# Two layers of a hybrid diffusion trunk: the layer loop written out, and the modulation of a layer made inside feed-forward blocks, two steps to a block

## The chip, the cores and the metric

One core of a Trainium2 chip. The metric is device time in microseconds of one execution of the kernel, the median over runs. Engines: TensorE (PE in the rows; PEld is its weight load), VectorE (DVE), ScalarE (ACT), GpSimd (POOL) and SyncE (SP), which issues nearly all loads. Each takes its instructions in the order of its own program and waits at semaphores.

## What is computed

Two layers; 128 context tokens and 512 latent tokens (640 columns) of width 1024 go through both together, each stream with its own modulation:

```
m = silu(cond) @ mod_w + mod_b        # 1024 -> 9216: three (shift, scale, gate)
x += 0.5 * g1 * ffn1(rms(x) * norm * (1 + sc1) + sh1)
x += gm * W_out [attention | conv | delta net | fourier](rms(x) * norm * (1 + scm) + shm)
x += 0.5 * g2 * ffn2(rms(x) * norm * (1 + sc2) + sh2)
ffn(h) = (silu(h @ w1) * (h @ w3)) @ w2      # 1024 -> 2816 -> 1024
```

One RMS norm ends it. Everything is float32; the large products are made from two rounded parts of each operand (`hh` + `hl`, `uh` + `ul`), three products for one.

## The kernel before, in words

The program of each engine is written out by hand, with semaphores between them; all loop over the two layers (`Fori(0, DEPTH)`).

**Feed-forward** (`feed_forward`, on PE lines 544 to 600). The 2816 inner columns go in 11 blocks of 256. In a block i TensorE makes `up(i, 0)` and `up(i, 1)`, each 128 columns of w1 (w = 0, to PSUM pair 0) and of w3 (w = 1, pair 1), 48 + 48 products of 320 columns; then `down(i - 1)`, the previous block's share of the output, 96 products. Block 0 is made with the normalisation. For each half ScalarE makes the SiLU (L987); VectorE multiplies it with the w3 product (`gated`, L1282); ScalarE makes the rounded part (L989); VectorE the rest (L1288), and for every output chunk adds gate times product to x (`residual`, L1262). Weights come into three raw buffers of 1 MB each, for w1, w3 and w2 (SP, L314); ScalarE rounds them (`hi_part`, L945), VectorE makes the rest (`lo_part`, L1214) and frees the raw buffer. In ScalarE's order (`chunk`, L984) the rounding of the next block's w1 and w3 stands behind the first half's L989 and ahead of the second half's SiLU.

**Modulation**. A step makes 512 of the 9216 values: SP loads two 1 MB pieces of mod_w into the two buffers `mraw` (`load_mod`, L322), each after the row products that used it before (`mod_free`); TensorE multiplies the two condition columns with them (`modulation_rows`, L531; each buffer is freed after its eight products); ScalarE copies the rows from PSUM (`modulation`, L970); TensorE turns them into columns (`modulation_cols`, L541; shown as L495); VectorE adds the bias (L1229). `modulation_ready` (L1233) makes the factors of a norm out of them and halves the gate of a feed-forward. A layer has 18 steps: six ahead of its first feed-forward (`MOD_AHEAD`), ten in that one's blocks 1 to 10, and two (`MOD_LATE`) ahead of its second. In a block the row products stand between `up(i, 0)` and `up(i, 1)`, the column products between `up(i, 1)` and `down(i - 1)`; `down` waits for VectorE's addition ahead of its second chunk, since the columns lie in a PSUM bank that it uses.

**SP's order** in a block of the first feed-forward (lines 345 to 349): w1 and w3 of block i, the two loads of the block's modulation step, w2 of block i.

**A norm** (`squares`, `sums`, `square_sums`, `roots`, `inverse_roots`, `norm`): ScalarE squares, GpSimd sums, TensorE adds over partitions (L515 to L523, shown as L495), ScalarE takes roots (L956), VectorE reciprocals (L1222), then VectorE (L1244, L1252) and ScalarE (L962) make the normalised chunks. `hi_first` and `lo_first` convert a feed-forward's first weights ahead of it.

**Start**: tables and x are loaded, x is transposed, the condition's SiLU is made after that, then the square sums, then the layer loop.

Of the kernel before, what the change touches and what calls it, by code (L numbers as in the profile page):

```python
# [35 lines left out]
MOD_LATE = 2  # L36
MOD_AHEAD = MOD_STEPS - (NB_FF - 1) - MOD_LATE
# [17 lines left out]
T_ID, T_ONE, T_MASK, T_NEG, T_TRI, T_SUM, T_BC, T_ROT = 0, 128, 256, 256 + 2 * LEVELS * 128, 0, 0, 0, 0  # L55
# [4 lines left out]
T_SC = T_ROT + 128  # L60
T_SEL = T_SC + 2
T_ALL = T_SEL + 2

# [8 lines left out]
def un_ff2(u):  # L72
    return 15 if u == 3 else 16
# [6 lines left out]
OUT_BLOCKS = (1, 1, 2)  # L80

# [15 lines left out]
def build(nc, a, tables, mixer_tables, outs):  # L97
    with ExitStack() as ctx:
# [27 lines left out]
        vcol = at("vcol", 128)[:]  # L126
# [3 lines left out]
        modT = at("modT", MODC * 2)[:].rearrange("p (c s) -> p c s", s=2)  # L130
# [52 lines left out]
        mrow = PTt[:, 12 * T + 4096:12 * T + 4608].rearrange("p (m n) -> p m n", m=2)  # L183
# [26 lines left out]
        mod_rows = ps_all[:, 4 * 512:6 * 512].rearrange("p (m n) -> p m n", m=2)[:, :, 0:BLK]  # L210
        mod_cols = bank(7, 8)
# [16 lines left out]
        tables_in, x_in, vec_in, out_done, st_in = S("tables_in"), S("x_in"), S("vec_in"), S("out_done"), S("st_in")  # L228
# [3 lines left out]
        vecT_done, x_ready = ev("vecT_done", 1), S("x_ready")  # L232
        mod_full = [S(f"mod_full{m}") for m in range(2)]
        mod_free = [ev(f"mod_free{m}", MOD_STEPS, 1) for m in range(2)]
        mrow_ready, mcol_done, mcol_used = ev("mrow_ready", MOD_STEPS), ev("mcol_done", MOD_STEPS, 1), ev("mcol_used", MOD_STEPS, 1)
# [65 lines left out]
        def _(sp):  # L301
            sp.dma_start(tb, tables).then_inc(tables_in, 16)
            sp.dma_start(xrow[:, 0, :], a["x_prompt"][0]).then_inc(x_in, 16)
            sp.dma_start(xrow[:, 1:NT, :], a["x_sample"][0].rearrange("(t p) n -> p t n", p=P)).then_inc(x_in, 16)
# [17 lines left out]
            def load_mod(l, m, use, block):  # L322

                sp.wait_ge(mod_free[m].sem, mod_free[m].at(l, use))
                v = a["mod_w"][bass.ds(l, 1)].rearrange("o (k p) n -> (o p) k n", p=P)
                sp.dma_start(mraw[m], v[:, :, bass.ds(block * BLK, BLK)]).then_inc(mod_full[m], 16)
# [10 lines left out]
            with sp.Fori(0, DEPTH) as l:  # L337
                def w(name):
                    return a[name][bass.ds(l, 1)].rearrange("o k n -> (o k) n")
                load_up(l, 0, w("ffn1_w1"), w("ffn1_w3"), RAW_FF1)  # L340
# [3 lines left out]
                load_down(l, 0, w("ffn1_w2"), RAW_FF1)  # L344
                with sp.Fori(1, NB_FF) as i:
                    load_up(l, i, w("ffn1_w1"), w("ffn1_w3"), RAW_FF1)
                    for m in range(2):
                        load_mod(l, m, i + (MOD_AHEAD - 1), 2 * i + (2 * (MOD_AHEAD - 1) + m))
                    load_down(l, i, w("ffn1_w2"), RAW_FF1)
# [22 lines left out]
                for n in range(MOD_STEPS - MOD_LATE, MOD_STEPS):  # L372
                    for m in range(2):
                        load_mod(l, m, n, 2 * n + m)
                load_down(l, 0, w("ffn2_w2"), RAW_FF2)
                with sp.Fori(1, NB_FF) as i:
                    load_up(l, i, w("ffn2_w1"), w("ffn2_w3"), RAW_FF2)
                    load_down(l, i, w("ffn2_w2"), RAW_FF2)
# [11 lines left out]
        def _(pool):  # L390
            pool.memset(vrow, 0.0)
            pool.drain().then_inc(vec_zero, 1)
# [14 lines left out]
            pool.wait_ge(cond_ready, 1)  # L407
            with pool.Fori(0, DEPTH) as l:
                one = bass.ds(l, 1)

                def vec(row, n, src):
                    pool.dma_start(vrow[row:row + n, :], src).then_inc(vec_in, 16)

                vecT_done_prev = l * 1 + 1
                pool.wait_ge(cond_ready, vecT_done_prev)
                vec(V_MODB, MODC, a["mod_b"][one].rearrange("o (k p) -> (o k) p", p=P))
                for n, name in enumerate(("norm_ffn1", "norm_mix", "norm_ffn2")):
                    vec(V_NORM + 8 * n, 8, a[name][one].rearrange("o (k p) -> (o k) p", p=P))
                vec(V_CONVB, 6, a["conv_b_w"][one].rearrange("o j (k p) -> (o j k) p", p=P))
                vec(V_CONVC, 18, a["conv_c_w"][one].rearrange("o j (k p) -> (o j k) p", p=P))  # L420
                for v, name in ((V_QN, "q_norm"), (V_KN, "k_norm"), (V_DN, "delta_norm")):
                    for g in range(2):
                        pool.dma_start(vrow[v:v + 1, g * HEAD:(g + 1) * HEAD], a[name][one]).then_inc(vec_in, 16)

                sums(l, 0)
# [63 lines left out]
            sums(DEPTH, 0)  # L489
# [3 lines left out]
        def _(pe):  # L493
# [31 lines left out]
            def modulation_rows(l, n):  # L525

                for m in range(2):
                    pe.wait_ge(mod_full[m], l * (16 * MOD_STEPS) + 16 * (n + 1))
                    for k in range(KC):
                        g = 32 * (k % 4)  # L530
                        mm = pe.matmul(mod_rows[g:g + 32, m, :], condP[:, k, :], mraw[m][:, k, :],  # L531
# [3 lines left out]
            def modulation_cols(l, n):  # L535
# [3 lines left out]
                for m in range(2):  # L539
                    for c in range(2):  # L540
                        mm = fp32(mod_cols[:, 4 * m + 2 * c:4 * m + 2 * c + 2], mrow[:, m, c * P:(c + 1) * P], tcol(T_SEL, 2))  # L541
                mm.then_inc(mcol_done.sem, 1)

            def feed_forward(l, f):
# [4 lines left out]
                def up(i, c):  # L549
                    for w in range(2):  # L550
                        u = 2 * w + c
# [18 lines left out]
                def down(i, n=None):  # L570
# [5 lines left out]
                    for o in range(KC):  # L576
                        if o == 1 and n is not None:
                            pe.wait_ge(mcol_used.sem, mcol_used.at(l, n + 1))
# [25 lines left out]
            pe.wait_ge(x_in, 32)  # L604
            n = 0
            for t in range(NT):
                for q in range(2):
# [7 lines left out]
            pe.wait_ge(st_in, 48)  # L615
            pe.transpose(bank(4, 128), vrow, ident).then_inc(cond_done, 1)
            pe.wait_ge(cond_ready, 1)
            for u in range(6):
                pe.sem_inc(unit_done[u].sem, 1)
            pe.wait_ge(xt_used, 10)  # L620
            square_sums(0, 0)

            with pe.Fori(0, DEPTH) as l:

                pe.wait_ge(vec_in, 16 * 12 * (l + 1))
                pe.wait_ge(acc_used.sem, acc_used.at(l, 0))
                pe.transpose(bank(6, 128), vrow, ident).then_inc(vecT_done.sem, 1)

                with pe.Fori(0, MOD_AHEAD) as i:
                    modulation_rows(l, i)  # L630
                    modulation_cols(l, i)
# [55 lines left out]
                def fourier_tokens(c):  # L687
# [7 lines left out]
                    mm.then_inc(f2_done.sem, 1)  # L695
                pe.wait_ge(proj_done.sem, proj_done.at(l, 1))
# [1025 lines left out]
```

## Time and profile before

| | us |
|---|---|
| median of 3 runs | 3558.47 (3553.93 to 3562.05) |
| profiled execution, first to last instruction | 3559.9 |
| TensorE busy in it | 3252.2 (91%) |
| VectorE, ScalarE, GpSimd busy | 1512.8, 876.7, 294.5 |
| mean granted TensorE clock | 0.914 of 2.4 GHz |
| moved by DMA | 258.77 MB |

The profiled execution's span is the only time that the profile gives for it. A stage's share of TensorE and its granted clock say whether that stage ends when TensorE does; a time in brackets in a row is how long the engine stood before it, and who released it.

### The profile page before, as it was taken

To read this page: it belongs to the slowest core of one execution; us is meant where nothing else is said; L and a number is where in the kernel's file an instruction comes from. 1 tells how busy PE (TensorE), PEld (TensorE's weight loads), DVE (VectorE), ACT (ScalarE), POOL (GpSimd) and SP (SyncE) were. 2 spreads that over 40 slices of the span, in tenths; PEclk is the share of its full clock that TensorE was granted. 3 is DMA by queue.
4 is the path that set the end of the run, shared out by engine and by line. 5 is a ranking of instruction groups with operands and counts; after the bars stand their busy time and mean duration, and the time that the engine had idled before them with its cause. 6 is when DMAs were issued, how large, how long until landed. Compare 5 with 4: busy or idle time off the path is not lost.

```text
span 3559.9 us, 54453 instructions
## 1 busy us (share of the span) xinstructions
PE 3252.2 (91%) x21815; PEld 3035.6 (85%) x21815; DVE 1512.8 (42%) x2402; ACT 876.7 (25%) x1254; POOL 294.5 (8%) x253
## 2 busy tenths in 40 slices
PE   4999998987799989999979999989878999899997
PEld 2899998974588789999959999989547888799997
DVE  1444445233445444444333444351444554444444
ACT  2312222232322322121122222132233323222121
POOL 1000001000224210000010000010003331000001
PEclk6999999996688899999979999999877879899998
DMA  6333331220000032222253333212100001222221
GB/s 223 112 118 118 118 118 59 72 68 3 2 2 0 12 108 71 71 71 71 95 178 118 118 118 118 94 48 63 56 1 4 0 0 60 95 71 71 71 71 42
DMA packets 218173, 258.77 MB, mean 73 GB/s; under 512 B 11804, under 2 KB 204420, under 8 KB 217696
## 3 DMA queue, kind: packets, MB, share of 16 engines
q1 hardware_dynamic: 215648, 250.56, 21.4%
q0 software_dynamic: 2432, 6.96, 0.6%
q8 instruction: 60, 0.98, 0.1%
q14 instruction: 33, 0.27, 0.0%
HBM read 254.34 MB, written 3.15 MB: 72 GB/s over the span
## 4 chain that ended last, share of the span: by engine, by line
issue 65%; PE 26%; DVE 3%; POOLq 2%; POOL 1%; DMA 1%; DVEq 1%; ACT 0%; SPq 0%; ACTq 0%
PE ps L495 15%; PE ps L508 8%; POOLq L406 2%; POOL dB L473 1%; PE ps L846 1%; PE ps L742 1%; DMA ub<-mixer_tables 0%; DVE ast L1445 0%; DVE pexp L1454 0%; DMA PT<-x_sample 0%; DVEq L1223 0%; PE ps L786 0%; DVE cv L1412 0%; DVE PT L1491 0%; PE ps L612 0%
## 5 line engine op out<-in xcount | busy, mean ns | idle before, releaser
L508 PE MATMUL ps<-hh,uh 128*128 128x320 f32 x3744 | 866.1, 313 | 41.7 <-DVE hl L1252 32.0
L508 PE MATMUL ps<-hl,uh 128*128 128x320 f32 x3744 | 860.7, 311 | 0.0
L508 PE MATMUL ps<-hh,ul 128*128 128x320 f32 x3744 | 859.2, 311 | 0.0
L508 PEld LDWEIGHTS ps<-hh,uh 128*128 128x128 f32 x3744 | 632.0, 190 | 56.1 <-DVE hl L1252 33.4
L508 PEld LDWEIGHTS ps<-hl,uh 128*128 128x128 f32 x3744 | 633.7, 190 | 0.0
L508 PEld LDWEIGHTS ps<-hh,ul 128*128 128x128 f32 x3744 | 632.6, 190 | 0.0
L1262 DVE SCALAR_TENSOR_TENSOR xT<-ps,modT,xT 128x128 f32<-128x128 f32 x736 | 371.4, 547 | 313.7 <-PE ps L508 312.8
L1214 DVE TENSOR_TENSOR ul<-raw,uh 128x1024 fp32r<-128x1024 f32 x322 | 390.1, 1234 | 265.5 <-ACT uh L945 245.1
L945 ACT CAST uh<-raw 128x1024 fp32r<-128x1024 f32 x322 | 323.8, 1046 | 447.9 <-PE ps L508 412.9
L1282 DVE TENSOR_TENSOR PT<-ps,PT 128x640 f32<-128x640 f32 x88 | 72.5, 824 | 739.0 <-PE ps L508 739.0
L508 PE MATMUL ps<-gh,uh 128*128 (+1 forms) x1408 | 326.5, 313 | 14.2 <-DVE ul L1214 14.2
L508 PE MATMUL ps<-gl,uh 128*128 (+1 forms) x1408 | 323.9, 312 | 0.0
L508 PE MATMUL ps<-gh,ul 128*128 (+1 forms) x1408 | 323.7, 311 | 0.0
L405 POOL TENSOR_TENSOR PT<-PT 128x640 f32<-128x640 f32 x42 | 67.3, 1603 | 2238.0 <-ACT PT L951 2233.3
L508 PEld LDWEIGHTS ps<-gh,uh 128*128 128x128 f32 x1408 | 237.8, 190 | 15.3 <-issue 15.3
L508 PEld LDWEIGHTS ps<-gl,uh 128*128 128x128 f32 x1408 | 238.5, 190 | 0.0
L508 PEld LDWEIGHTS ps<-gh,ul 128*128 128x128 f32 x1408 | 238.2, 190 | 0.0
L473 POOL TENSOR_TENSOR dB<-dLT,tb 128x512 f32<-128x512 f32 x140 | 186.8, 1348 | 299.3 <-DVE dLT L1539 223.7
L989 ACT CAST gh<-PT 128x640 f32 (+1 forms) x88 | 64.0, 727 | 594.1 <-DVE PT L1282 594.1
L495 PE MATMUL ps<-dT,dB 128*128 128x128 f32 x960 | 149.6, 306 | 24.1 <-issue 20.7
L987 ACT ACTIVATE PT<-ps 128x640 f32<-128x640 f32 x88 | 62.0, 705 | 411.5 <-PE ps L508 411.5
L495 PEld LDWEIGHTS ps<-dT,dB 128*128 128x128 f32 x960 | 134.0, 216 | 30.4 <-issue 30.4
(221 smaller groups left out, 2746.4 us busy)
## 6 DMA issues: line engine op xcount, KB each, us to landing
raw<-ffn_w SPq DMA_DIRECT2D x264, 512.0 KB
PT<-mod_w SPq DMA_DIRECT2D x72, 1024.0 KB, 6.3
raw<-w_in SPq DMA_DIRECT2D x40, 512.0 KB
raw<-w_out SPq DMA_DIRECT2D x8, 768.0 KB
ub<-mixer_tables POOLq DMA_DIRECT2D x2, 2176.0 KB, 8.5
out<-PT SPq DMA_DIRECT2D x5, 512.0 KB, 2.7
PT<-x_sample SPq DMA_DIRECT2D x1, 2048.0 KB, 13.3
raw<-w_out SPq DMA_DIRECT2D x16, 128.0 KB
```

Of the source, the lines that this page charges most:

```text
L405: pool.tensor_tensor(ssum, sqr[:, 0, :] if c == 1 else ssum, sqr[:, c % 2, :], ALU.add).then_inc(sum_ready.sem, 1)
L406: pool.drain()
L473: pool.tensor_tensor(b["B0" if lv % 2 == 0 else "B1"], b["LT"], mask(d, lv).rearrange("p (o n) -> p o n", o=1).to_broadcast([P, 4, 128]), ...
L495: return pe.matmul(out, lhsT, rhs, start=start, stop=stop, skip_group_check=loose)
L508: last = pe.matmul(pair(q)[:, lo:hi], wt[:, wk * P:(wk + 1) * P], mv(mk, lo, hi), start=start and i == 0 and p_ == 0, stop=stop and i == n ...
L742: mm = pe.transpose(tiles5(4)[:, t, :], pexp[:, k % 2, t * P:(t + 1) * P], ident)
L945: act.copy(un_view(un[u][0], kind), raw_view(s, c, kind)).then_inc(hi_done[u].sem, 1)
L987: act.activation(sil[:, c, :], pair(q), ACT.Silu).then_inc(sil_ready.sem, 1)
L989: act.copy(gh[:, bass.ds(2 * (i % 2) + c, 1), :].rearrange("p o t -> p (o t)"), gf[:, c, :]).then_inc(gh_ready.sem, 1)
L1214: ve.tensor_tensor(un_view(un[u][1], kind), raw_view(s, c, kind), un_view(un[u][0], kind).bitcast(F32), ALU.subtract).then_inc(split_full[ ...
L1262: i = ve.scalar_tensor_tensor(xT[:, o, lo:hi], pair(q)[:, lo:hi], modT[:, gate_chunk + o, s:s + 1], xT[:, o, lo:hi], ALU.mult, ALU.add)
L1282: ve.tensor_tensor(gf[:, c, :], pair(q), sil[:, c, :], ALU.mult).then_inc(gf_ready.sem, 1)
```

## The change

Layers are a Python loop, so that each is written out with constant semaphore counts, and each layer has its own modulation columns (`mods[l]`) and vectors (`lcol[l]`). Steps go in pairs (`MOD_PAIRS` = 9 a layer): rows of two steps, one ScalarE copy of both, eight column products, one VectorE addition. Layer 0: two pairs ahead (`MOD_AHEAD`), seven in blocks 1 to 7 of its first feed-forward. Layer 1: nine pairs, in blocks 1 to 9 of layer 0's second feed-forward. None ahead of the second feed-forwards. The two `mraw` buffers stay. The factor 0.5 moves from the gate into `gated`. At the start the tables' first columns, then x in five pieces are loaded; the condition's SiLU comes first, and the square sums behind the two pairs. Layer 1's first weights are converted at the end of layer 0 (`ahead`).

```diff
+def mod_plan(l, f):
+    if l == 0:
+        return (0, MOD_AHEAD, MOD_PAIRS - MOD_AHEAD) if f == 0 else (1, 0, MOD_PAIRS)
+    return (l, 0, 0)
...
+            def load_ff(l, f, w1, w3, w2):
+                base = RAW_FF1 if f == 0 else RAW_FF2
+                ml, first, pairs = mod_plan(l, f)
+                load_down(l, 0, w2, base)
+                if pairs:
+                    with sp.Fori(1, 1 + pairs) as i:
+                        load_up(l, i, w1, w3, base)
+                        for h in range(2):
+                            for m in range(2):
+                                n = 2 * i + (2 * (first - 1) + h)
+                                load_mod(ml, m, n, 2 * n + m)
+                        load_down(l, i, w2, base)
...
-                with sp.Fori(0, MOD_AHEAD) as i:
-                    for m in range(2):
-                        load_mod(l, m, i, 2 * i + m)
...
+                if l == 0:
+                    for n in range(2 * MOD_AHEAD):
+                        for m in range(2):
+                            load_mod(0, m, n, 2 * n + m)
+                        if n == 0:
+                            load_up(l, 0, w("ffn1_w1"), w("ffn1_w3"), RAW_FF1)
+                    sp.dma_start(tb[:, T_HEAD:T_ALL], tables[:, T_HEAD:T_ALL]).then_inc(masks_in, 16)
...
-                for n in range(MOD_STEPS - MOD_LATE, MOD_STEPS):
-                    for m in range(2):
-                        load_mod(l, m, n, 2 * n + m)
...
-                with pe.Fori(1, NB_FF) as i:
-                    up(i, 0)
-                    n = i + (MOD_AHEAD - 1)
-                    if f == 0:
+                if pairs:
+                    with pe.Fori(1, 1 + pairs) as i:
+                        up(i, 0)
+                        n = i + (first - 1)
                         pe.wait_ge(acc_used.sem, acc_used.at(l, abase + 8 * i - 8))
-                        modulation_rows(l, n)
-                    up(i, 1)
-                    if f == 0:
-                        modulation_cols(l, n)
-                    down(i - 1, n if f == 0 else None)
+                        modulation_rows(ml, 2 * n, 0)
+                        up(i, 1, lambda: modulation_rows(ml, 2 * n + 1, 1))
+                        modulation_cols(ml, n)
+                        down(i - 1, n)
...
+            for n in range(MOD_AHEAD):
+                modulation_rows(0, 2 * n, 0)
+                modulation_rows(0, 2 * n + 1, 1)
+                modulation_cols(0, n)
...
             pe.wait_ge(xt_used, 10)
             square_sums(0, 0)
...
+                def chunk(i, c, more, q=0, mod=False):
                     n = 2 * NB_FF * f + 2 * i + c
                     act.wait_ge(unit_done[c].sem, unit_done[c].at(l, ub_[c] + i + 1))
                     act.activation(sil[:, c, :], pair(q), ACT.Silu).then_inc(sil_ready.sem, 1)
+                    if mod and c == 1:
+                        modulation(ml, i + (first - 1))
                     act.wait_ge(gf_ready.sem, gf_ready.at(l, n + 1))
                     act.copy(gh[:, bass.ds(2 * (i % 2) + c, 1), :].rearrange("p o t -> p (o t)"), gf[:, c, :]).then_inc(gh_ready.sem, 1)
-                    if f == 0 and c == 0 and not (isinstance(i, int) and i == 0):
-                        modulation(l, i + (MOD_AHEAD - 1))
                     if more:
                         hi_w13(i + 1, c)
...
-                    ve.tensor_tensor(gf[:, c, :], pair(q), sil[:, c, :], ALU.mult).then_inc(gf_ready.sem, 1)
+                    ve.scalar_tensor_tensor(gf[:, c, :], pair(q), 0.5, sil[:, c, :], ALU.mult, ALU.mult).then_inc(gf_ready.sem, 1)
...
-                feed_forward(l, 1)
+                feed_forward(l, 1, (lambda: lo_first(l + 1, 0)) if l + 1 < DEPTH else None)
```

In `up`, the function given as third argument is called between the w1 products and the w3 products of that half.

## Rows read from the trace of the kernel before

**Rows 1.** Windows: engine busy us (instructions), granted clock, DMA share, GB/s

```profile
core 0: us, PE busy (x) PEld busy (x) DVE busy (x) ACT busy (x) POOL busy (x), PEclk, DMA share, GB/s
49.10:97.00 47.90, 31.55 (x242) 16.84 (x240) 13.39 (x21) 10.07 (x16) 0.00 (x0) 0.56 0.89 292
97.00:602.00 505.00, 498.98 (x3559) 487.28 (x3560) 212.93 (x318) 111.69 (x137) 5.83 (x4) 0.99 0.33 108
1312.00:1775.00 463.00, 455.26 (x3080) 454.74 (x3081) 203.75 (x295) 101.32 (x123) 0.00 (x0) 0.99 0.22 73
...
238.50:252.60 14.10, 14.10 (x100) 14.10 (x97) 3.28 (x3) 3.29 (x4) 0.00 (x0) 1.00 0.55 175
...
238.00:245.00 7.00, 7.00 (x56) 6.59 (x49) 3.28 (x3) 3.05 (x4) 0.00 (x0) 1.00 1.08 347
...
1773.00:1779.00 6.00, 6.00 (x23) 6.00 (x24) 1.01 (x2) 0.74 (x1) 0.00 (x0) 0.50 0.01 3
```

**Rows 2.** Timeline of SP's queue, first feed-forward of layer 0: start, us, line, loads

```profile
229.10 3.83 SPq L314 DMA_DIRECT2D raw<-ffn_w  x6
238.00 1.20 SPq L326 DMA_DIRECT2D PT<-mod_w  x2
274.29 3.60 SPq L314 DMA_DIRECT2D raw<-ffn_w  x6
```

**Rows 3.** Timeline of one block of that feed-forward: start, us, engine [idle before, releaser]

```profile
236.63 1.93 PE L531 MATMUL ps<-PT,condP 128*32 128x256 f32 x32
238.74 0.59 ACT L970 COPY PT<-ps 128x512 f32<-128x512 f32 x1 [0.28 <-PE ps L531]
...
240.63 1.05 ACT L945 CAST uh<-raw 128x1024 fp32r<-128x1024 f32 x1 [0.36 <-DMA raw<-ffn_w]
...
245.84 0.70 ACT L987 ACTIVATE PT<-ps 128x640 f32<-128x640 f32 x1 [4.15 <-PE ps L508]
...
252.68 0.95 PE L495 MATMUL ps<-tb,PT 128*128 128x2 f32 x8
```

**Rows 4.** Timeline of VectorE's gating, second feed-forward of layer 0, blocks without modulation

```profile
1360.93 0.82 DVE L1282 TENSOR_TENSOR PT<-ps,PT 128x640 f32<-128x640 f32 x1 [5.81 <-PE ps L508]
...
1403.17 0.82 DVE L1282 TENSOR_TENSOR PT<-ps,PT 128x640 f32<-128x640 f32 x1 [7.87 <-PE ps L508]
```

**Rows 5.** Line 326 (modulation loads) between 100 and 600 us: issue to landing

```profile
DMA to landing us min/median/max: 5.3/6.6/7.9
```

**Rows 6.** Timeline of TensorE at the last `down`, second feed-forward of layer 0

```profile
1772.80 0.90 PE L508 MATMUL ps<-gh,uh 128*128 128x320 f32 x2 [3.58 <-DVE ul L1214]
```

**Rows 7.** Timeline of one step of modulation ahead of layer 0

```profile
63.18 1.93 PE L531 MATMUL ps<-PT,condP 128*32 128x256 f32 x16
...
68.80 1.87 PE L495 MATMUL ps<-tb,PT 128*128 128x2 f32 x8 [0.82 <-ACT PT L970]
...
70.60 1.93 PE L531 MATMUL ps<-PT,condP 128*32 128x256 f32 x16
```

**Rows 8.** Timeline ahead of the second feed-forward of layer 0

```profile
1296.38 4.17 DVE L1222 RECIPROCAL PT<-PT 128x320 f32<-128x320 f32 x2 [0.50 <-ACT PT L956]
...
1310.59 1.94 DVE L1244 SCALAR_TENSOR_TENSOR PT<-xT,mA,PT 128x128 f32<-128x128 f32 x4
```

**Rows 9.** Timeline ahead of the first feed-forward of layer 1

```profile
1797.45 4.16 DVE L1222 RECIPROCAL PT<-PT 128x320 f32<-128x320 f32 x2 [6.50 <-ACT PT L956]
...
1846.64 1.94 DVE L1244 SCALAR_TENSOR_TENSOR PT<-xT,mA,PT 128x128 f32<-128x128 f32 x4
```

**Rows 10.** Timeline of the start of the kernel

```profile
45.10 4.02 PE L495 MATMUL ps<-PT,tb 128*128 128x320 f32 x8 [22.19 <-POOL PT L405]
...
49.15 0.95 ACT L956 ACTIVATE PT<-ps,tb 128x320 f32<-128x320 f32 x2 [4.25 <-PE ps L495]
...
93.89 1.94 DVE L1244 SCALAR_TENSOR_TENSOR PT<-xT,mA,PT 128x128 f32<-128x128 f32 x4
...
97.05 0.90 PE L508 MATMUL ps<-hh,uh 128*128 128x320 f32 x2 [4.08 <-DVE hl L1252]
```

More of the change, by code:

```diff
@@ L125, in build @@
         vrow = at("vrow", 128)[:]
-        vcol = at("vcol", 128)[:]
+        lrow = [at(f"lrow{l}", 128)[:] for l in range(DEPTH)]
+        lcol = [at(f"lcol{l}", 128)[:] for l in range(DEPTH)]
         condP = at("condP", KC * 32)[:].rearrange("p (k m) -> p k m", k=KC)
@@ L129, in build @@
         fcol = at("fcol", 8)[:]
-        modT = at("modT", MODC * 2)[:].rearrange("p (c s) -> p c s", s=2)
+        mods = [at(f"modT{l}", MODC * 2)[:].rearrange("p (c s) -> p c s", s=2) for l in range(DEPTH)]
         mA = at("mA", 48)[:].rearrange("p (n c s) -> p n c s", n=3, c=KC)
@@ L371, in _ @@
                 sp.wait_ge(oc_lo.sem, oc_lo.at(l, 1))
-                for n in range(MOD_STEPS - MOD_LATE, MOD_STEPS):
-                    for m in range(2):
-                        load_mod(l, m, n, 2 * n + m)
[L375 to L378, printed above, removed]
+                load_ff(l, 1, w("ffn2_w1"), w("ffn2_w3"), w("ffn2_w2"))
             sp.wait_ge(fin_e, 2)
@@ L391, in _ @@
             pool.memset(vrow, 0.0)
+            for l in range(DEPTH):
+                pool.memset(lrow[l], 0.0)
             pool.drain().then_inc(vec_zero, 1)
@@ L488, in _ @@
                 sums(l, 2)
-            sums(DEPTH, 0)
+                sums(l + 1, 0)
         @block.tensor
@@ L547, in feed_forward, with up @@
                 abase = ACC_FF1 if f == 0 else ACC_FF2
-                def up(i, c):
+                ml, first, pairs = mod_plan(l, f)
+                def up(i, c, between=None):
                     for w in range(2):
+                        if w and between:
+                            between()
                         u = 2 * w + c
@@ L982, in hi_w2 @@
                         hi_part(l, 2, g, rb_ + i, ub_[4 + g] + i, "rows", f * OUT_BLOCKS[2])
-                def chunk(i, c, more, q=0):
+                ml, first, pairs = mod_plan(l, f)
+                def chunk(i, c, more, q=0, mod=False):
                     n = 2 * NB_FF * f + 2 * i + c
@@ L996, in feed_forward @@
                     chunk(0, c, True, 2 * c)
-                with act.Fori(1, NB_FF - 1) as i:
-                    hi_w2(i - 1)
-                    for c in range(2):
-                        chunk(i, c, True)
+                for lo, hi, mod in ((1, 1 + pairs, True), (1 + pairs, NB_FF - 1, False)):
+                    if lo < hi:
+                        with act.Fori(lo, hi) as i:
+                            hi_w2(i - 1)
+                            for c in range(2):
+                                chunk(i, c, True, mod=mod)
                 hi_w2(NB_FF - 2)
@@ L1033, in hi_first @@
                         hi_part(l, s, c, (RAW_FF1, RAW_FF2)[f], (0, un_ff2(2 * s + c))[f], "cols", f * OUT_BLOCKS[s])
-            with act.Fori(0, DEPTH) as l:
-                hi_first(l, 0)
-                with act.Fori(0, MOD_AHEAD) as i:
-                    modulation(l, i)
+            for c in range(KC):
+                squares(0, 0, c)
+                if c % 4 == 3:
+                    modulation(0, c // 4)
+                if c == 3:
+                    hi_first(0, 0)
+            roots(0, 0)
+            for l in range(DEPTH):
                 def hi_cols(s, use, un_use, cs=(0, 1), kind="cols", extra=0):
@@ L1202, in _ @@
                 roots(l, 2)
-                for n in range(MOD_STEPS - MOD_LATE, MOD_STEPS):
-                    modulation(l, n)
-                feed_forward(l, 1)
+                feed_forward(l, 1, (lambda: hi_first(l + 1, 0)) if l + 1 < DEPTH else None)
         @block.vector
@@ L1298, in down, with step @@
                             ve.wait_ge(unit_done[5].sem, unit_done[5].at(l, ub_[5] + i + 1))
-                        residual(o, 2 + o % 2, 24 * st + 16)
-                def step(i, more):
+                        residual(l, o, 2 + o % 2, 24 * st + 16)
+                ml, first, pairs = mod_plan(l, f)
+                def step(i, more, mod=False):
                     lo_w13(i, 1)
@@ L1311, in between @@
                     def between(o):
-                        if o == 0 and f == 0:
-                            modulation(l, i + (MOD_AHEAD - 1))
+                        if o == 0 and mod:
+                            modulation(ml, i + (first - 1))
+                            ve.drain()
                         if o == 2:
@@ L1322, in feed_forward @@
                         lo_w13(1, 0)
-                with ve.Fori(1, NB_FF - 1) as i:
-                    step(i, True)
+                for lo, hi, mod in ((1, 1 + pairs, True), (1 + pairs, NB_FF - 1, False)):
+                    if lo < hi:
+                        with ve.Fori(lo, hi) as i:
+                            step(i, True, mod)
                 step(NB_FF - 1, False)
                 lo_w2(NB_FF - 1)
-                if f == 0:
+                if f == 0 or l + 1 < DEPTH:
                     ve.drain()
-                    modulation_ready(1)
+                    modulation_ready(l + f, 1 - f)
                     ve.drain()
```

195 lines of the change are left out of this document (99 added, 96 removed).

## Prediction

> **What bounds the kernel now.** I read the stages first [rows 1]. In the feed-forward stretches TensorE is busy 499 of 505 us and 455 of 463, with a granted clock of 0.99: they end when TensorE does. In the stretch ahead of the first one, where six steps of modulation are made, it is busy 32 of 48, the clock is 0.56, and DMA moves 292 GB/s: that waits for weights and for the chain row product, ScalarE copy, column product, VectorE add. Such stretches (this one, layer 1's, and two short ones ahead of the second feed-forwards) are what the change shortens or removes. So a step moved into a feed-forward block costs its own TensorE time there, as long as nothing makes TensorE wait.
>
> Next, one block of the first feed-forward in layer 0 [rows 1 to 3]. Count t from its start at 222.5 us. Each `up` half and `down` takes 14.1 us of dense products at full clock, the row products of one step 1.93, their columns 0.95, and the blocks are 45.18 us apart (SP's weight loads at 229.10 and 274.29). A block without modulation, in the second feed-forward, is 42.24 us (VectorE's gating at 1360.93 and 1403.17) [rows 4].
>
> The row to keep is ScalarE's second conversion at 240.63, t = 18.1 [rows 3]: it was released by the DMA of next block's w3. SP issues w2 of this block and w1, w3 of the next from t = 6.6 [rows 2], 3.15 MB; they are in at t = 18, just when ScalarE wants them, ahead of its SiLU at t = 23.3. The modulation load follows at t = 15.5, once row products have freed its buffer, and has a whole block to land. All of SP's loads stand in one order.
>
> **What the change does to that order.** With two steps to a block there are still two buffers (one per half step). SP's order becomes: w1 and w3 of block i; two loads for step A; two for step B; w2 of block i; then w1 and w3 of block i+1. Step B's loads wait until row products A have freed the buffers, t = 15.5 in the same block. Everything behind waits too: w2 and the next w1, w3 move from t = 6.6 to 16.8 at the earliest, and stand behind 2.1 MB of step B.
>
> When they land: from 229.10 the same five loads (3.15 MB, then the 2.1 MB of modulation) came in with the last landing 7.9 us after its issue at 238.8, so 5.24 MB took 17.6 us; between 238 and 245 the rate was 347 GB/s [rows 1, 2, 5]. Starting at 15.5, step B is in at about 24 and the next w3 at 33.1.
>
> Who waits. TensorE reaches rows B at t = 14.1 + 2.0 + 7.05 = 23.2: the second buffer costs it nothing to 1 us, and I count nothing since the same wait would shorten the next one. ScalarE is worse off. It takes its queue in order: SiLU of the first half, its cast, then the conversions of the next block's w1 and w3, and behind these the SiLU of the second half and, new, the copy of the modulation rows (it stood ahead of the conversions at 238.74 [rows 3]). It goes on at 33.2, and then needs a conversion (1.05), the SiLU (0.70) and the copy, now twice as wide (0.59 for 512 columns, at the SiLU's pace for 640 about 1.1): t = 36.2 with a semaphore. TensorE has ended rows B and the second half at 23.2 + 2.0 + 7.05 = 32.2 and waits for that copy before its column products: 4.0 us. VectorE's part (conversion, gating, add) runs beside the 3.7 us of columns and the first output chunk of `down`.
>
> The clock. After a stop of 3.58 us TensorE ran at the lower of its levels (0.50, 1.2 GHz) for 6 us: 23 products in them, where 14.1 us of the block hold 100 [rows 1, 6]. A stop of 4.0 should do the same. Eight column products then take 2 x 1.87 us [rows 7], not 2 x 0.95, and `down` loses between 1.2 (6 us of slowness in all, 3.7 of them columns) and 3 us (6 us of dense products); I take 2.0. Block: 36.2 + 3.7 + 14.1 + 2.0 = **56.0 us**.
>
> **The sum.**
> - Layer 0, first feed-forward: seven such blocks, 7 x (56.0 − 45.18) = +75.7; three blocks lose their step, 3 x (42.24 − 45.18) = −8.8.
> - Layer 0, second: nine of ten, 9 x (56.0 − 42.24) = +123.8.
> - Layer 1, first: ten blocks without, −29.4.
> - The two late steps ahead of each second feed-forward go. In layer 0 the normalisation starts at 1310.59 where the reciprocals end at 1300.6 [rows 8]: −10, and the same for layer 1, −20.
> - Layer 1's six steps ahead: start at 1846.64, reciprocals done at 1801.6 [rows 9]: −45.
> - Start of the kernel: first block product at 97.05 now [rows 10]. The new order makes four steps, condition first. By 347 GB/s tables' head, x and the first step are in at 17 us, and a step behind the 2.1 MB of w1 and w3 at 29. Rows of step 2 end near 30, copy 1.1 and slow columns 3.7 at 35; two more steps, one of which is loaded meanwhile, at 7.4 us of 2.1 MB a step and the rows' own time [rows 7], end near 46, with copy and columns at 51. The square sums now stand behind the columns on TensorE: 4.0 us, roots 1, first normalised chunk to first product 3.2 [rows 10], reciprocals 4.2 [rows 8]: product near 63.5. −33, estimated, bounds −20 to −45.
> - Layer 1's first conversions now lie between the last w2 conversion and the last residuals of layer 0: four VectorE conversions at 1.23, partly under the w2 stop of [rows 6]: +1.5. Transposing layer 1's vectors in the mixer: +0.5. The factor 0.5 in the gating (same operands, 88 times on VectorE, which is idle 5.8 us or more ahead of each [rows 4]) and constant semaphore counts in place of computed ones: nothing, and if that cover fails, under 0.1 us each. SP loads the rest of the tables (1.7 MB, 5 us) behind step 4 and ahead of block 0's w2, which is wanted a block later; GpSimd loads layer 1's twelve vectors behind its first sums, with nothing to do until the first feed-forward ends: nothing.
>
> Total: +161.3 − 96.0 = **+65**. The profiled execution spans 3559.9 us, 1.4 above the median of the runs; I add the difference to the median: 3558.5 + 65 = **3624 us**. Without any stop a block would take 45.18 + 2.0 + 0.95 = 48.1 and the sum be 7 x 2.9 − 8.8 + 9 x 5.9 − 29.4 − 96 = −61: the change pays unless a stop costs over 3.8 us a block.
>
> **Rivals.**
> 1. *ScalarE is hardly late: faster.* The copy that TensorE waits for comes with w3, and 17.6 us for 5.24 MB is made of loads with pauses in SP's issue between them; back to back, in one queue, they could be quicker. The change pays from the point where the stop, clock included, is under 3.8 us a block, that is with w3 in by t = 30 and the clock kept. With w3 in by t = 29 or sooner the stop is 0 and the time 3558.5 − 61 = 3497; with it at t = 29.5, half a microsecond a block, 3505. Against it: no stretch in [rows 1] passes 347 GB/s, and at that rate 5.24 MB take 15.1 us without any latency: t = 30.6. Chance 0.10. The Trainium skill, "DMA: Bandwidth & Descriptors", section on the anatomy of one DMA, has a rule that gives this case: 2.0 us plus bytes at 436 GB/s, 14.0 us for 5.24 MB. The trace disagrees with it, by the 17.6 us measured for these bytes and the 347 GB/s; the limit of about 358 GB/s from HBM in that page's "Specifications" agrees.
> 2. *The stop is there, the clock stays.* Columns 1.9, `down` 14.1: block 52.2, 16 x 3.8 = 61 less than my sum: 3563. Against it the 0.50 after 3.58 us [rows 6]. 0.08.
> 3. *The next step's loads get in between.* Step A of the next block is issued at t = 25 behind w3. If the engines served both by turns, w3 would come up to 6 us later: 16 x 6 more, 3720. Against it: modulation issued at 238.0 did not keep w3 from landing at 240.4. 0.07.
>
> **The numbers.** 0.75 for the forecast. A measurement of this kernel can tell about 0.2%, 7 us. The forecast's own bounds: block 55.2 to 58.0 (−13 to +32), start +13 to −12. The range 3560 to 3685 also takes in rival 2, and leaves out rivals 1 and 3. Faster 0.11 (rival 1 and a little of rival 2), same 0.05, slower 0.84.
>
> **What would show it.** Right: in the 7 + 9 blocks with modulation SP's w2, w1, w3 issue right after step B's loads, ScalarE's conversion waits some 15 us for the DMA of w3, TensorE stands some 4 us ahead of its column products, granted clock 0.5 after, blocks 56 us apart; in layer 1 blocks of 42.2, first normalisation right behind the reciprocals. Wrong: mod blocks of 48 us, or ScalarE released by TensorE and not by the DMA; that would make it faster than before.

## The result, and the profile after

| | before | after |
|---|---|---|
| median of 6 runs each, side by side, us | 3556.20 (3542.16 to 3568.45) | 3576.82 (3569.18 to 3591.57) |
| ratio after / before | | 1.0061, interval 1.0032 to 1.0089 |
| profiled execution's span, us | 3559.9 | 3567.4 |
| mean granted TensorE clock | 0.914 | 0.917 |

Slower, as forecast, by 11 to 32 us where 65 was forecast; the time lies in the range, near its lower end, but below the forecast's own bounds for block and start (3599 to 3669). The profiled execution of the changed kernel was the quickest of its six (3569.18 us), so the two profiles differ by 7.5 us where the medians differ by 20.6; where some 9 of these 13 us lie is told below.

TensorE has as much to do as before, 3256.4 us against 3252.2. The line of busy times (us) on the changed kernel's page of the profile:

```profile
PE 3256.4 (91%) x21815; PEld 3051.0 (86%) x21815; DVE 1511.2 (42%) x2380; ACT 869.9 (24%) x1235; POOL 297.0 (8%) x255
```

The kernel cut into stages at the first block product behind each norm. In the timeline of TensorE after the change these are the rows below (start, us, then the idle time before in brackets and its releaser) and, for layer 1's mixer, 2385.58:

```profile
66.72 0.87 PE L530 MATMUL ps<-hh,uh 128*128 128x320 f32 x2 [8.11 <-DVE hl L1283]
...
634.85 0.87 PE L530 MATMUL ps<-hh,uh 128*128 128x320 f32 x2 [8.09 <-DVE hl L1283]
...
1308.50 0.87 PE L530 MATMUL ps<-hh,uh 128*128 128x320 f32 x2 [8.11 <-DVE hl L1283]
...
1897.76 0.87 PE L530 MATMUL ps<-hh,uh 128*128 128x320 f32 x2 [8.10 <-DVE hl L1283]
...
3062.99 0.87 PE L530 MATMUL ps<-hh,uh 128*128 128x320 f32 x2 [8.10 <-DVE hl L1283]
```

Against the same products of before (97.05 in [rows 10], then 616.48, 1313.75, 1849.81, 2367.03, 3053.20) this gives, in us:

| stage | before | after | difference | forecast |
|---|---|---|---|---|
| start | 97.1 | 66.7 | −30.3 | −33 |
| first feed-forward, layer 0 | 519.4 | 568.1 | +48.7 | +66.9 |
| mixer, layer 0, and the two late steps | 697.3 | 673.7 | −23.6 | −9.5 |
| second feed-forward, layer 0, and layer 1's six steps ahead | 536.1 | 589.3 | +53.2 | +80.3 |
| first feed-forward, layer 1 | 517.2 | 487.8 | −29.4 | −29.4 |
| mixer, layer 1, and the two late steps | 686.2 | 677.4 | −8.8 | −10 |
| the rest | 506.7 | 504.4 | −2.3 | 0 |
| sum | | | +7.5 | +65.3 |

The signs are as forecast. What the change does to the order of the loads is seen in the timeline of SP's queue after it, first feed-forward of layer 0 (start, us, line, loads; compare [rows 2]):

```profile
227.20 7.26 SPq L325 DMA_DIRECT2D raw<-ffn_w  x6
234.90 44.48 SPq L337 DMA_DIRECT2D PT<-mod_w  x4
279.58 6.08 SPq L325 DMA_DIRECT2D raw<-ffn_w  x6
```

The run of four modulation loads takes 44 us: the first two go at once, the last two wait for row products, and the six weight loads (two pieces each of w2, w1 and w3) come right behind these. Blocks are as far apart as the weight loads: 227.20 to 439.90 over four of them, 53.2 us, and by their column products 53.4 on average over the two stages. Forecast were 56.0; before it was 45.18.

Inside one such block, from the timeline of all engines (t counts from its start at 210.3; compare [rows 3]):

```profile
225.78 1.23 SPq L337 DMA_DIRECT2D PT<-mod_w  x2
227.20 7.26 SPq L325 DMA_DIRECT2D raw<-ffn_w  x6
233.60 1.93 PE L553 MATMUL ps<-PT,condP 128*32 128x256 f32 x32
239.58 1.05 ACT L976 CAST uh<-raw 128x1024 fp32r<-128x1024 f32 x1 [13.24 <-DMA raw<-ffn_w]
242.60 1.04 ACT L976 CAST uh<-raw 128x1024 fp32r<-128x1024 f32 x1 [1.97 <-DMA raw<-ffn_w]
243.55 0.70 ACT L1020 ACTIVATE PT<-ps 128x640 f32<-128x640 f32 x1
244.15 1.00 ACT L1001 COPY PT<-ps 128x1024 f32<-128x1024 f32 x1
245.20 1.95 PE L517 MATMUL ps<-tb,PT 128*128 128x2 f32 x16 [2.43 <-ACT PT L1001]
```

The chain is the one forecast, link by link: step B issued once rows A have freed its buffers, w2 and the next w1 and w3 behind it, ScalarE standing 13.24 and 1.97 us for their DMA, the SiLU and the copy behind the conversion, TensorE standing for the copy. The stop is 2.43 us, not 4.0. The clock around it, in windows of the same block and, in the last row, of a block of layer 0's second feed-forward:

```profile
core 0: us, PE busy (x) PEld busy (x) DVE busy (x) ACT busy (x) POOL busy (x), PEclk, DMA share, GB/s
233.00:237.00 4.00, 4.00 (x47) 2.88 (x46) 0.00 (x0) 0.00 (x0) 0.00 (x0) 1.00 1.05 388
242.60:245.20 2.60, 0.17 (x2) 0.00 (x0) 1.52 (x2) 2.55 (x3) 0.00 (x0) 1.00 1.10 348
245.20:247.10 1.90, 1.90 (x17) 1.90 (x18) 0.44 (x1) 1.33 (x2) 0.00 (x0) 1.00 1.10 348
247.10:250.50 3.40, 3.40 (x15) 3.40 (x15) 0.22 (x2) 1.29 (x2) 0.00 (x0) 0.51 0.21 65
...
1643.20:1650.00 6.80, 6.80 (x30) 6.80 (x30) 0.72 (x4) 2.62 (x3) 0.00 (x0) 0.50 0.34 106
```

In the first block the columns still run at 2.4 GHz (1.00), and behind them the clock is at 1.2 GHz for 3.4 us of `down`. It fell in every one of the 16 blocks with modulation: in two of them behind the columns, as here, in the other 14 while the columns ran, 0.4 to 1.8 us behind their start. There the columns took longer, as in the block of the last row, in TensorE's timeline:

```profile
1642.84 3.24 PE L517 MATMUL ps<-tb,PT 128*128 128x2 f32 x16 [2.60 <-ACT PT L1001]
```

The clock stayed at 1.2 GHz for 3.4 us in five blocks and for 6.8 us in eleven. And the wait is there in every one, by the list of TensorE's waits in 90 to 470 us (us in all, times, the longest) and in 1340 to 1815 us, on average 2.5 us:

```profile
PE ps L517 <- ACT PT L1001: 18.7, 7, 3.6
...
PE ps L517 <- ACT PT L1001: 22.0, 9, 2.6
```

What was to be gained came. The norms ahead of layer 0's second feed-forward and of layer 1's first stand right behind the reciprocals now (1300.99 + 4.17 to 1305.24, 0.08 us; before, 10 and 45 us, [rows 8, 9]), in VectorE's timeline:

```profile
1300.99 4.17 DVE L1256 RECIPROCAL PT<-PT 128x320 f32<-128x320 f32 x2 [0.17 <-ACT PT L987]
1305.24 1.94 DVE L1275 SCALAR_TENSOR_TENSOR PT<-xT,mA,PT 128x128 f32<-128x128 f32 x4
...
1890.26 4.16 DVE L1256 RECIPROCAL PT<-PT 128x320 f32<-128x320 f32 x2 [3.88 <-ACT PT L987]
1894.50 1.94 DVE L1275 SCALAR_TENSOR_TENSOR PT<-xT,mA,PT 128x128 f32<-128x128 f32 x4
```

### The profile page after: what moved, and what is told of

The parts are those of the page before. It is cut to its first block, busy times and chain, and to the rows that moved or that the text cites. A ratio compares the mean times of both kernels' runs of the same rounds, so it can differ in the third digit from the quotient of the medians.

```text
span 3567.4 us, 53105 instructions
## 1 busy us (share of the span) xinstructions
PE 3256.4 (91%) x21815; PEld 3051.0 (86%) x21815; DVE 1511.2 (42%) x2380; ACT 869.9 (24%) x1235; POOL 297.0 (8%) x255
## 4 chain that ended last, share of the span: by engine, by line
issue 63%; PE 28%; DVE 4%; POOLq 2%; POOL 1%; DVEq 1%; ACT 1%; DMA 0%; ACTq 0%
PE ps L517 16%; PE ps L530 9%; POOLq L430 2%; PE ps L881 1%; POOL dB L495 1%; PE ps L777 1%; DMA ub<-mixer_tables 0%; DVE ast L1486 0%; DVE pexp L1495 0%; PE ps L821 0%; DVE cv L1453 0%; DVE PT L1532 0%; DVE dE L1567 0%; DVE dTT L1605 0%; DVE dLT L1580 0%
## 5 line engine op out<-in xcount | busy, mean ns | idle before, releaser
L530 PE MATMUL ps<-gh,uh 128*128 (+1 forms) x1408 | 339.8, 324 | 15.3 <-DVE ul L1248 14.3
L530 PE MATMUL ps<-gl,uh 128*128 (+1 forms) x1408 | 335.1, 321 | 0.0
L530 PE MATMUL ps<-gh,ul 128*128 (+1 forms) x1408 | 333.4, 319 | 0.0
L1313 DVE SCALAR_TENSOR_TENSOR PT<-ps,PT 128x640 f32<-128x640 f32 x88 | 72.4, 823 | 573.5 <-PE ps L530 573.5
L530 PEld LDWEIGHTS ps<-gh,uh 128*128 128x128 f32 x1408 | 249.8, 200 | 16.7 <-issue 15.2
L530 PEld LDWEIGHTS ps<-gl,uh 128*128 128x128 f32 x1408 | 250.0, 199 | 0.0
L530 PEld LDWEIGHTS ps<-gh,ul 128*128 128x128 f32 x1408 | 248.0, 197 | 0.0
```

Source lines behind the costliest of these rows:

```text
L530: last = pe.matmul(pair(q)[:, lo:hi], wt[:, wk * P:(wk + 1) * P], mv(mk, lo, hi), start=start and i == 0 and p_ == 0, stop=stop and i == n ...
L1313: ve.scalar_tensor_tensor(gf[:, c, :], pair(q), 0.5, sil[:, c, :], ALU.mult, ALU.mult).then_inc(gf_ready.sem, 1)
```

## The experiments

The theory: what the change costs is not the modulation's work in the blocks but one wait. SP's second pair of modulation loads waits for buffers and holds back the weights behind it; these hold back ScalarE's conversions; the copy of the rows stands behind the conversions; TensorE stops for the copy, and its clock falls. The rivals: the blocks are dear because of the work itself; or the written-out layers cost time. A second question is how the price of 5.2 us a block (53.4 less the 48.2 without a stop) divides into stop and clock.

### The weights ahead of the modulation, in SP's queue

```diff
+                    load_up(l, 1, w1, w3, base)
                     with sp.Fori(1, 1 + pairs) as i:
-                        load_up(l, i, w1, w3, base)
                         for h in range(2):
                             for m in range(2):
                                 n = 2 * i + (2 * (first - 1) + h)
                                 load_mod(ml, m, n, 2 * n + m)
-                        load_down(l, i, w2, base)
-                if pairs < NB_FF - 1:
-                    with sp.Fori(1 + pairs, NB_FF) as i:
+                            if h == 0:
+                                load_down(l, i, w2, base)
+                                load_up(l, i + 1, w1, w3, base)
+                    load_down(l, 1 + pairs, w2, base)
+                done = 2 + pairs if pairs else 1
+                if done < NB_FF:
+                    with sp.Fori(done, NB_FF) as i:
                         load_up(l, i, w1, w3, base)
                         load_down(l, i, w2, base)
```

> Edit: in a block with modulation SP issues step A's loads, then w2 and the next block's w1 and w3, then step B's loads; all else as in the changed kernel. Theory 1 (the weights stand behind step B's loads, ScalarE waits for w3 and holds the copy of the modulation rows behind that wait): ScalarE's conversion is released by the DMA by t = 18 or not at all, the stop of 2.4 us ahead of the column products goes and the lower clock after it; the second buffer of step B may come 1 to 1.5 us late for its rows. Blocks 48 to 49.5 us apart in place of 53.1, 16 times: about 3505 us, ratio to the kernel before 0.984 to 0.988. Theory 2 (the stop is the pair's own chain: rows B, a copy of twice the width and eight columns are too much for the 7 us of the last products): the stop stays at 2.4 us, about 3577 us, ratio 1.006.

Measured: 3494.62 us, ratio to before 0.9848 (0.9818 to 0.9879). The timeline of one block:

```profile
204.13 3.72 SPq L325 DMA_DIRECT2D raw<-ffn_w  x6
...
213.16 10.49 SPq L337 DMA_DIRECT2D PT<-mod_w  x4
...
216.15 1.05 ACT L980 CAST uh<-raw 128x1024 fp32r<-128x1024 f32 x1 [1.49 <-DMA raw<-ffn_w]
...
223.14 1.01 ACT L1005 COPY PT<-ps 128x1024 f32<-128x1024 f32 x1 [1.35 <-PE ps L557]
...
230.15 1.84 PE L521 MATMUL ps<-tb,PT 128*128 128x2 f32 x16
```

and a window over two blocks:

```profile
200.00:300.00 100.00, 100.00 (x762) 95.25 (x761) 40.41 (x58) 19.54 (x22) 0.00 (x0) 1.00 0.45 147
```

ScalarE converts w3 12 us after SP's issue, the copy ends 6 us ahead of the columns, and TensorE is busy in 100.00 of 100 us at full clock. Weight loads stand 48.2 us apart (204.13 to 396.85 over four). Nothing but the order of loads in the blocks changed, and it gave back 82 us by the medians (76 by the ratios 1.0061 and 0.9848), beside 16 blocks times 5.2, 83: as far as the noise lets one tell, the whole loss of the blocks is the wait. The work itself costs 48.2 − 42.24 = 5.9 us for two steps.

### The copy ahead of the conversions, on ScalarE

SP's order stays as in the change. The conversion of the next w1 moves behind the copy.

```diff
                     if mod and c == 1:
                         modulation(ml, i + (first - 1))
+                        hi_w13(i + 1, 0)
...
-                    if more:
+                    if more and not (mod and c == 0):
                         hi_w13(i + 1, c)
```

> Edit: SP's order as in the changed kernel; in a block with modulation ScalarE converts the next block's w1 and w3 (first halves) behind the SiLU of the second half and the copy of the modulation rows, not ahead of them. Theory 1: the weights land as late as before, t = 32, ScalarE still waits for them, but the copy no longer stands behind: no stop ahead of the column products, blocks of 48 to 48.6 us, about 3500 us, ratio 0.982 to 0.986. Theory 2 (the pair's own chain): 1.006. Theory 3 (late weights hold TensorE whatever stands where, because VectorE's second parts of them come ahead of its gating and its modulation add): the stop moves behind the first output chunk, at least 2 us a block, 3530 to 3577 us.

Measured: 3493.71 us, 0.9838 (0.9812 to 0.9864). In the timeline of one block:

```profile
215.34 7.08 SPq L325 DMA_DIRECT2D raw<-ffn_w  x6
221.75 1.93 PE L553 MATMUL ps<-PT,condP 128*32 128x256 f32 x32
223.75 1.01 ACT L1001 COPY PT<-ps 128x1024 f32<-128x1024 f32 x1 [1.19 <-PE ps L553]
...
227.53 1.05 ACT L976 CAST uh<-raw 128x1024 fp32r<-128x1024 f32 x1 [2.77 <-DMA raw<-ffn_w]
230.54 1.05 ACT L976 CAST uh<-raw 128x1024 fp32r<-128x1024 f32 x1 [1.97 <-DMA raw<-ffn_w]
230.75 1.84 PE L517 MATMUL ps<-tb,PT 128*128 128x2 f32 x16
```

The weights are as late as in the change: from SP's issue to the conversion of w3 15.2 us pass, there 15.4. Now that holds nobody up: what TensorE wants next from ScalarE is the copy, done at 224.8, and the converted weights only a block's `down` later. So in this order late loads cost nothing; in the change the wait needed both, late loads and the copy queued behind them. Blocks are 48.14 us apart, and over two of them the window shows TensorE busy throughout at full clock. The two edits repair the same link from its two ends.

```profile
215.00:311.00 96.00, 96.00 (x736) 91.52 (x735) 36.62 (x55) 19.72 (x22) 0.00 (x0) 1.00 0.47 153
```

### Both orders at once

> Edit: the changed kernel with both repairs, SP's weights ahead of step B's loads and ScalarE's copy ahead of the conversions. Theory 1: either one alone has taken the stop away, so both together give what each gave, ratio 0.983 to 0.985. If each had left a part (late rows B in the one, a late second part of w3 in the other): 0.978 to 0.982.

Measured: 3506.36 us, 0.9842 (0.9820 to 0.9864), the same as either alone, within the intervals. So neither edit had left a wait in the blocks that the other removes, as far as these times tell.

### Work in place of the stop

Fourteen products whose result nobody reads, between the second half and the columns; the load order stays as in the change.

```diff
                         up(i, 1, lambda: modulation_rows(ml, 2 * n + 1, 1))
+                        for _ in range(14):
+                            pe.matmul(pair(3)[:, 0:320], hh[:, 0, 0:P], hh[:, 0, 0:320], start=True, stop=True)
```

> Edit: the changed kernel with 14 more products of 320 columns (operands and results unused, some 2.06 us at full clock) between the second half of a block and its column products, where TensorE stands 2.43 us. It adds work to TensorE. If the lower clock behind the stop costs what the trace says (3.4 or 6.8 us at half speed, 2.4 us a block): the clock stays up, blocks of 50.7 us in place of 53.1, about 3539 us, ratio 0.995. If the clock is not set by this stop: the blocks stay at 53.1 or grow, 3577 us, 1.006.

Measured: 3543.38 us, 0.9960 (0.9940 to 0.9980): about 33 us quicker than the change by the medians, though each block has 2.2 us more to do. In the timeline of one block:

```profile
241.90 2.21 PE L625 MATMUL ps<-hh 128*128 128x320 f32 x14
244.48 1.95 PE L517 MATMUL ps<-tb,PT 128*128 128x2 f32 x16 [0.37 <-ACT PT L1003]
```

The stop left is 0.37 us here; over the first feed-forward it is 4.2 us in six waits, where it was 18.7 in seven. The clock still fell in three of the seven blocks, none of them behind 335 us, and in three of the nine of the other stretch. A window over two blocks without a fall:

```profile
335.00:436.00 101.00, 99.94 (x758) 94.64 (x758) 37.08 (x54) 19.30 (x22) 0.00 (x0) 1.00 0.43 141
```

and the columns of two such blocks in the timeline:

```profile
348.47 1.95 PE L517 MATMUL ps<-tb,PT 128*128 128x2 f32 x16 [0.81 <-ACT PT L1003]
...
399.18 1.95 PE L517 MATMUL ps<-tb,PT 128*128 128x2 f32 x16 [0.25 <-ACT PT L1003]
```

In the change 335 to 440 has 0.95. The block is 51.4 us (226.49 to 432.01 over four) against 53.2, and 51.9 on average over the two stages against 53.4. The columns start as late as in the change, 18.0 us behind the issue of the weight loads in both (226.49 to 244.48, and 227.20 to 245.20), so what is gained lies behind that start, where only the clock differs. The blocks whose clock stayed up give the whole price: from 348.47 to the columns at 449.77, over two blocks, each is 50.65 us. That is 2.5 us above the 48.14 without a stop, for the 14 products and what is left of the stop, and about 2.7 us below the 53.4 of the change, for the lower clock. So the 5.2 us are about half stop and half clock.

### The layers written out, nothing else

The kernel before, with each engine's layer loop as a Python loop. TensorE's line is shown; the other four engines have the same edit:

```diff
-            with pe.Fori(0, DEPTH) as l:
+            for l in range(DEPTH):
```

> Edit: the kernel before with its layer loop replaced by a Python loop on all five engines, nothing else. The forecast counted nothing for constant semaphore counts: ratio 0.998 to 1.002. Rival: computed counts and the jump back cost something in the mixers, where the changed kernel's trace is 13 us quicker than its removed steps explain in layer 0 (and not in layer 1): ratio 0.995 to 0.997.

Measured: 3553.26 us, 0.9991 (0.9973 to 1.0010): no difference. It settles the rival on the written-out layers. It is no source of the short mixer either: the first one takes 690.5 us here (613.68 to 1304.14).

### The same wait, put into the kernel before

The layers written out as in the run above, with one step to a block as before. Only SP's order changes, so that the weights stand behind a modulation load that waits.

```diff
-                with sp.Fori(1, NB_FF) as i:
-                    load_up(l, i, w("ffn1_w1"), w("ffn1_w3"), RAW_FF1)
-                    for m in range(2):
-                        load_mod(l, m, i + (MOD_AHEAD - 1), 2 * i + (2 * (MOD_AHEAD - 1) + m))
-                    load_down(l, i, w("ffn1_w2"), RAW_FF1)
+                load_up(l, 1, w("ffn1_w1"), w("ffn1_w3"), RAW_FF1)
+                for m in range(2):
+                    load_mod(l, m, MOD_AHEAD, 2 * MOD_AHEAD + m)
+                with sp.Fori(1, NB_FF - 1) as i:
+                    for m in range(2):
+                        load_mod(l, m, i + MOD_AHEAD, 2 * i + (2 * MOD_AHEAD + m))
+                    load_down(l, i, w("ffn1_w2"), RAW_FF1)
+                    load_up(l, i + 1, w("ffn1_w1"), w("ffn1_w3"), RAW_FF1)
+                load_down(l, NB_FF - 1, w("ffn1_w2"), RAW_FF1)
```

> Edit: the kernel before, layers written out, with one thing moved: in the first feed-forwards SP issues the next block's modulation loads, which wait for this block's row products, ahead of w2 and of the next block's w1 and w3. One step to a block, its copy stays ahead of ScalarE's conversions. Theory 1 (late weights in SP's one order are the cause, whatever modulation does): 5.24 MB from t = 15.5 put w3 at t = 32 to 33 in 9 blocks of each layer; ScalarE waits some 14 us for it; the stop comes not ahead of the columns but behind the first chunk of down, where VectorE's modulation add stands behind the second part of w3 and the gating: add done at t = 35.2, TensorE there at 32.9, 2.0 to 2.6 us, and 1.7 to 2.4 us of the lower clock. 18 blocks x 3.7 to 5.0 us: 3625 to 3648 us, ratio 1.019 to 1.025. Theory 2 (the pair's chain): no stop, ratio 0.999.

Measured: 3612.79 us, 1.0168 (1.0147 to 1.0189), below the 1.019 to 1.025 expected. In the timeline of one block:

```profile
290.76 1.22 SPq L326 DMA_DIRECT2D PT<-mod_w  x2
292.23 7.23 SPq L314 DMA_DIRECT2D raw<-ffn_w  x6
304.48 1.05 ACT L949 CAST uh<-raw 128x1024 fp32r<-128x1024 f32 x1 [12.36 <-DMA raw<-ffn_w]
...
310.37 0.15 DVE L1233 TENSOR_TENSOR modT<-ps,vcol 128x8 f32 x1
310.65 0.55 PE L512 MATMUL ps<-gh,uh 128*128 x2 [2.34 <-DVE modT L1233]
```

and the clock behind the stop and over five blocks:

```profile
310.60:314.10 3.50, 3.45 (x23) 3.46 (x24) 2.23 (x5) 2.60 (x3) 0.00 (x0) 1.00 0.00 0
...
290.00:530.00 240.00, 227.52 (x1652) 220.50 (x1648) 91.98 (x136) 46.67 (x55) 0.00 (x0) 1.00 0.33 109
```

The order of loads makes a wait here too, with no pair of steps and with the copy ahead of the conversions: TensorE stands 2.34 us in this block, 23.4 in nine of them. It stands at VectorE's addition (and so ahead of `down`'s second chunk), which waits for the second half's gating; the SiLU for that gating stands behind the late conversions. So what late loads cost depends on what is queued behind the conversions that wait for them: the SiLU and the copy in the change, the SiLU here, neither of them in the run with the copy moved.

The first two blocks are 50.0 us apart, those behind 47.7 to 47.9, instead of 45.18. What missed is the clock: it stays at 1.00 in most blocks and fell in two of nine, so that the blocks cost the stop and little more (the stage takes 548.1 us, against 516.9 with the layers written out: 31.2 more, 23.4 of them stops). The two that lost it had the longest stops:

```profile
163.92 0.90 PE L512 MATMUL ps<-gh,uh 128*128 x2 [3.32 <-DVE modT L1233]
...
213.67 0.56 PE L512 MATMUL ps<-gh,uh 128*128 x2 [3.02 <-DVE modT L1233]
```

Over both layers the clock was kept behind the 14 stops of 2.2 to 2.5 us, and lost behind three of the four of 3.0 to 3.3 us.

## Why the prediction was right or wrong

The path was forecast rightly. What failed is the size of two terms of the sum: the stop ahead of the column products, and what the lower clock behind it costs.

**Who waits: right.** The order of the loads, the row that shows it, and the engine that stands for it are as forecast; two edits, each to one queue, remove the wait and its price.

**The size of the stop: wrong, 2.5 us on average for 4.0.** In the block shown, with 2.43, step B was issued at t = 15.4 (forecast 15.5), and TensorE stood from t = 32.4 (32.2). But w3 was in at t = 32.3, 16.8 us behind the issue, not at 33.1 after 17.6. And the chain conversion, SiLU, copy, counted end to end at 3.1 us with its semaphore, ended at t = 34.8, 2.5 us later, for the three overlap on ScalarE by a tenth of a microsecond each and the copy took 1.00 and not 1.1. That is about 1.5 us a block. The 17.6 us were themselves read a little long: the 7.9 us in them are the longest landing of [rows 5], and the load of that block landed in 7.7.

**The clock behind the stop: wrong in place and size, about 2.7 us for 3.8.** It falls as forecast, in every block, but 0.4 to 2.1 us behind the start of the columns and not ahead of them. The eight column products took 1.95 to 3.24 us where 3.7 was counted. The forecast had 1.8 us for slow columns and 2.0 for `down`; the runs give about 2.7 for both. Block: 48.2 without a stop, 2.5 of stop, 2.7 of clock, 53.4 us; forecast 56.0.

**The sum, put right.** These two terms, 2.6 us in each of 16 blocks, are some 42 of the 45.3 us (18.2 and 27.1) by which the two stages with modulation came out below the forecast. The forecast's sum of +65.3 less 45.3 is +20.0, beside +20.6 by the medians. That the two meet so closely is in part luck: the other stages came out 12.5 us below the forecast in the profiles, and the interval of the ratio spans 11 to 32 us. The bounds given for the block (55.2 to 58.0) were too narrow, since they held the stop and the clock's place fixed; the time lies in the range only because that was widened for rival 2, which did not come true.

**Without any stop: right.** A block of 48.1 and a time of 3497, a ratio of 0.983, were worked out; the runs with one edit have 48.2 and 48.14, and the three without the wait have ratios of 0.9848, 0.9838 and 0.9842, whose intervals all hold 0.983. The point from which the change pays, 3.8 us a block, is bracketed: at 3.7 (51.9 in the run with 14 more products) the ratio is 0.9960, at 5.2 it is 1.0061.

**The other terms.** Layer 1's first feed-forward −29.4, as forecast; the hit to the tenth is luck, for in the other traces this stage takes 519.0 us with the steps of before in its blocks and 487.8 to 492.2 without. The steps ahead of layer 1 and the late ones: gone, with the norm 0.08 us behind the reciprocals. The start −30.3 for −33: the square sums took 4.61 us and not 4.0, and started at 54.00, later than the sum had it. Three terms costed at nothing (the factor 0.5, constant counts, the moved table and vector loads) show nowhere as a wait in the stages where they lie.

**Mixer of layer 0: −23.6 for −9.5, in the main not the change.** Within it, one stretch of attention has the same 315 products in both kernels; in the windows of before

```profile
844.70:940.90 96.20, 70.90 (x315) 48.92 (x316) 39.45 (x88) 29.65 (x54) 4.79 (x6) 0.71 0.01 2
```

and after

```profile
859.90:948.20 88.30, 60.83 (x315) 42.27 (x316) 39.01 (x88) 29.65 (x54) 4.78 (x6) 0.83 0.01 2
```

the granted clock is 0.71 and 0.83, and 7.9 us of the 14 lie here. With one step to a block the stage takes 697.3, 690.5 and 690.3 us in three kernels, with pairs 673.7, 677.0, 679.9, 678.7 and 682.8 in five: on average 14.3 less, of which 9.5 is the forecast. So by this estimate about 9 of the 14 us are how these two profiled executions fell. The mixer of layer 1 has 689.3 and 675.4 us by the same averages, 13.9 less where 10 was forecast. The 4 to 5 us that are left in each layer are open; no run isolates them.

**The rivals.** ScalarE hardly late (1): wrong in the change, w3 was in at t = 32.3 and not by 30; its price is what both repairs show. But the bound of t = 30 does not come out of the forecast's own sums: with the clock kept, a stop under 3.8 us needs w3 only by t = 32.9, and it was in before that. So the stop alone, 2.5 us, would have left the change a gain, and the lower clock with it made the loss. The 347 GB/s held against this rival are the most in the rows read, not in the traces: from 233 to 237 us of the block shown DMA moves 388. The Trainium skill, "DMA: Bandwidth & Descriptors", section on the anatomy of one DMA, has a fit of 2.0 us plus bytes at 436 GB/s for one load that GpSimd issues; put to the eight loads on SP's queue, 5.24 MB, as the prediction does, it gives an estimate of 14.0 us. The trace has 16.8, but that is not the case that the page measured. The limit of about 358 GB/s in the "Specifications" of that page of the Trainium skill, which the prediction found to agree, is passed by the 388 GB/s. The clock stays (2): wrong in the change, in 16 blocks of 16; in the kernel before with late weights it was right in most blocks. The next step's loads in between (3): wrong, w3 came earlier and not later.

## What to carry to other kernels

Where one queue issues all loads in order, a load that waits for its buffer delays every load behind it: put those that are wanted soon, and that can go at once, ahead of it, and the same on an engine, where the short work that another engine stands for (here the SiLU and the copy) belongs ahead of conversions that wait for DMA. Here the idea of the change was good and its order was not: with either order mended, the same work in the same blocks is 1.5 to 1.6% quicker than before (ratios 0.9848 and 0.9838), where the change as made is 0.6% slower. To price such a change, follow the load order of one block to the first engine that is late, and give the stop and the clock behind it separate bounds.

## What the hardware showed that was not expected

Whether a short stop of TensorE takes its clock is not told by the length of the stop alone. In the change, stops of 2.35 to 3.64 us were followed by products of two columns: the clock fell to 1.2 GHz in 16 blocks of 16, 0.4 to 2.1 us behind the start of these products. In the kernel before with late weights, the stops were followed at once by `down`'s products of 320 columns: 2.4 GHz was kept behind all 14 stops of 2.2 to 2.5 us, and lost behind three of the four of 3.0 to 3.3 us. So at some 2.4 us the two kernels differ, and what follows the stop differs with them; no run here changes that alone. With 14 more products in the place of the stop, still followed by the two-column products, the clock fell in 6 of 16, and what is left of the stop does not tell in which: it fell behind 0.37 us and stayed behind 0.81. With no stop, the two-column products ran in every block and the clock stayed at 1.00 (200 to 300 and 215 to 311 us in the two mended kernels). The forecast took the first case from a stop of 3.58 us ahead of `down` [rows 6], and had the fall at the end of the stop; these runs have it later, and not always.
